# Mixture-of-experts stage: next expert's gate and up matmuls ahead of this one's turn and down, loads in that order, 8 instead of 10 experts with 128 rows

### What does this kernel compute?

```python
# D_MODEL 1024, SEQ 512, N_EXPERTS 32, TOP_K 2, D_EXPERT 512, DEPTH 2, all float32
h2 = rms_norm(x, norm2_g[l]).reshape(B * S, D)
experts, weights = hier_route(h2, ...)        # top-1 group of 4, then top-2 of its 8 experts
# rows sorted by expert (flat_e), each expert's rows xb, then
hid = jax.nn.silu(xb @ w_gate[e]) * (xb @ w_up[e])     # 1024 -> 512
y   = hid @ w_down[e]                                  # 512 -> 1024
x   = x + sum over the token's two experts of weight * y
```

### What does the change do?

Four things change. (1) TensorE's step for an expert is split in `inward` (gate and up of its windows) and `outward` (turn and down); `inward` of expert p+1 runs ahead of `outward` of expert p. ScalarE's work is split in the same way. (2) SyncE issues gate and up of expert p+1 ahead of down of expert p; what each load waits for is the same semaphore as before. (3) 8 experts have two windows instead of 10: 40 windows a layer, in four bodies of 10. (4) Between the layers ScalarE waits for the last stores and reports them (`y_all`, which the gather of the rows waits for) ahead of `first_chunks` of the next layer, not after it.

```diff
@@ -104,36 +104,38 @@
 OVER_SLOTS = (5, 3, 2)
 
 
-FIRST_BODY = ((2, 0), (2, 1), (1, 0), (1, 1), (2, 2), (1, 2), (2, 3), (1, 3))
-NEXT_BODY = ((2, 0), (1, 0), (1, 1), (1, 2), (2, 1), (1, 3), (1, 4), (1, 5))
+BODY = ((2, 0), (2, 1), (1, 0), (1, 1), (1, 2), (1, 3), (1, 4), (1, 5))
+LATER_BODY = ((2, 0), (1, 0), (1, 1), (1, 2), (2, 1), (1, 3), (1, 4), (1, 5))
 BODIES = NE // 8
-NDOUBLE = 4 + 2 * (BODIES - 1)
-NWIN = 12 + 10 * (BODIES - 1)
-
-
-def windows_before(j, p):
-
-    if isinstance(j, int):
-        return sum(n for n, _ in FIRST_BODY[:p])
-    return sum(n for n, _ in NEXT_BODY[:p])
+NDOUBLE = 2 * BODIES
+NWIN = 10 * BODIES
+
+
+def body(j):
+    return BODY if isinstance(j, int) and j == 0 else LATER_BODY
+
+
+def place(l, j, p):
+
+    n, i = body(j)[p]
+    at = sum(x for x, _ in body(j)[:p])
+    r = 2 * j + i if n == 2 else 6 * j + NDOUBLE + i
+    return n, slice(r, r + 1) if isinstance(r, int) else bass.ds(r, 1), 10 * j + (NWIN * l + at), at % 2
 
 
 def uses_before(l, j, p, w):
 
-    if isinstance(j, int):
-        return (NWIN * l + windows_before(j, p) + w) // 2
-    return 5 * j + (NWIN * l + 2 + windows_before(j, p) + w) // 2
-
-
-def place(l, j, p):
-
-    n, i = (FIRST_BODY if isinstance(j, int) else NEXT_BODY)[p]
-    at = windows_before(j, p)
-    if isinstance(j, int):
-        r = i if n == 2 else NDOUBLE + i
-        return n, slice(r, r + 1), NWIN * l + at, at % 2, 16 * (16 * l + p // 2 + 1)
-    r = (2 * j + 2 if n == 2 else 6 * j + NDOUBLE - 2) + i
-    return n, bass.ds(r, 1), 10 * j + (NWIN * l + 2 + at), at % 2, 64 * j + 16 * (16 * l + p // 2 + 1)
+    return 5 * j + (NWIN * l + sum(x for x, _ in body(j)[:p]) + w) // 2
+
+
+def arrived_at(l, j, p):
+
+    return 64 * j + 16 * (16 * l + p // 2 + 1)
+
+
+def last_of(j):
+
+    return j - 1, 7
 
 
 def dense_slot(l, j):
@@ -539,11 +541,12 @@
                     sp.wait_ge(*slot_free(l, s))
                     sp.dma_start(expert_view(k, s), expert_source(k, slice(p, p + 1))).then_inc(exp_loaded[s], 16)
 
-            def loads(j, p):
-                idx = place(l, j, p)[1]
+            def loads(j, p, ks):
+                _, idx, W, _ = place(l, j, p)
+                freed = W - body(j)[p - 1][0]
                 e = sp.value_load(eidx[0:1, idx], min_val=0, max_val=NE - 1)
-                freed = place(l, j, p)[2] - ((NEXT_BODY if not isinstance(j, int) or p < 2 else FIRST_BODY)[p - 1][0])
-                for k, s in enumerate(EXPERT_SLOTS[p % 2]):
+                for k in ks:
+                    s = EXPERT_SLOTS[p % 2][k]
                     sp.wait_ge(down_done if k == 2 else gu_done, 2 * freed)
                     sp.dma_start(expert_view(k, s), expert_source(k, bass.ds(e, 1))).then_inc(exp_loaded[s], 16)
 
@@ -551,10 +554,14 @@
                 first_loads(p)
             sp.wait_ge(ranks_ready, l + 1)
             for p in range(2, 8):
-                loads(0, p)
+                loads(0, p, (0, 1))
+                if p > 2:
+                    loads(0, p - 1, (2,))
             with sp.Fori(1, BODIES) as j:
                 for p in range(8):
-                    loads(j, p)
+                    loads(j, p, (0, 1))
+                    loads(*((j, p - 1) if p else last_of(j)), (2,))
+            loads(*last_of(BODIES), (2,))
 
             sp.wait_ge(tab_ready, l + 1)
             nov = sp.value_load(ovn[0:1, 0:1], min_val=0, max_val=MAXOV)
@@ -902,31 +909,39 @@
                 first.then_inc(done, 1)
                 last.then_inc(done, 1)
 
-            def position(j, p):
-                n, _, W, q0, arrived = place(l, j, p)
-                wg, wu, wd = EXPERT_SLOTS[p % 2]
-                pe.wait_ge(exp_loaded[wg], arrived)
-                pe.wait_ge(exp_loaded[wu], arrived)
+            def inward(j, p):
+                n, _, W, q0 = place(l, j, p)
+                wg, wu, _ = EXPERT_SLOTS[p % 2]
+                pe.wait_ge(exp_loaded[wg], arrived_at(l, j, p))
+                pe.wait_ge(exp_loaded[wu], arrived_at(l, j, p))
                 for w in range(n):
                     pe.wait_ge(xw_ready, W + w + 1)
                     wait(pe, hid_done, W + w - 1)
                     gate_up((q0 + w) % 2, wg, wu, gu_done)
+
+            def outward(j, p):
+                n, _, W, q0 = place(l, j, p)
+                wd = EXPERT_SLOTS[p % 2][2]
                 for w in range(n):
                     pe.wait_ge(hid_done, W + w + 1)
                     wait(pe, hidT_out, W + w - 1)
                     pe.sem_inc(turn_begun, 1)
                     turn_hidden((q0 + w) % 2, hid_turned)
-                pe.wait_ge(exp_loaded[wd], arrived)
+                pe.wait_ge(exp_loaded[wd], arrived_at(l, j, p))
                 for w in range(n):
                     pe.wait_ge(hidT_out, W + w + 1)
                     wait(pe, y_out, W + w - 1)
                     down((q0 + w) % 2, wd, down_done)
 
             for p in range(8):
-                position(0, p)
+                inward(0, p)
+                if p:
+                    outward(0, p - 1)
             with pe.Fori(1, BODIES) as j:
                 for p in range(8):
-                    position(j, p)
+                    inward(j, p)
+                    outward(*((j, p - 1) if p else last_of(j)))
+            outward(*last_of(BODIES))
 
             o, all_windows = ov[l], NWIN * (l + 1)
             pe.wait_ge(tab_ready, l + 1)
@@ -1213,13 +1228,16 @@
             def hidden_out(q, done):
                 act.activation(hidT[q][:], bank[2 + q][:, 0:4 * WIN].rearrange("p (f t) -> p f t", f=4), ACT.Copy).then_inc(done, 1)
 
-            def position(j, p):
-                n, idx, W, q0, _ = place(l, j, p)
-                e = act.value_load(eidx[0:1, idx], min_val=0, max_val=NE - 1)
+            def inward(j, p):
+                n, _, W, q0 = place(l, j, p)
                 for w in range(n):
                     act.wait_ge(gu_done, 2 * (W + w) + 2)
                     wait(act, hid_done, W + w - 1)
                     silu((q0 + w) % 2, silu_done)
+
+            def outward(j, p):
+                n, idx, W, q0 = place(l, j, p)
+                e = act.value_load(eidx[0:1, idx], min_val=0, max_val=NE - 1)
                 for w in range(n):
                     act.wait_ge(hid_turned, W + w + 1)
                     wait(act, down_done, 2 * (W + w) - 2)
@@ -1261,14 +1283,14 @@
                     for h in range(2):
                         act.dma_start(ybuf[bass.ds(row, WIN), h * 512:(h + 1) * 512],
                                       ysb[0][h * WIN:(h + 1) * WIN, :]).then_inc(o["store"], 16)
-            if l + 1 < DEPTH:
-
-                act.wait_ge(o["over"], 1)
-                first_chunks(l + 1)
             for q in range(2):
                 act.wait_ge(y_stored[q], 16 * all_windows)
             act.wait_ge(o["store"], 32 * nov + 32)
             act.sem_inc(y_all, 1)
+            if l + 1 < DEPTH:
+
+                act.wait_ge(o["over"], 1)
+                first_chunks(l + 1)
         squares("fin", TT, lambda t: xres[:, t, :], lambda t: act.wait_ge(combined, (DEPTH - 1) * TT + t + 1))
 
 
...
```

More of the change, by code:

```diff
@@ L1724, in products @@
             def products(j, p):
-                n, _, W, q0, _ = place(l, j, p)
+                n, _, W, q0 = place(l, j, p)
                 for w in range(n):
```

### Where does the old version spend its time?

The page is one execution under the profiler, slowest core; times in us unless marked ns, Lnnn a source line. Parts: engine busy times, 40 slices in busy tenths (PEclk is TensorE's granted clock), DMA queues, the critical chain, the costliest instruction groups (busy, mean ns, idle before and its releaser), DMA issues.

```text
span 2419.2 us, 30880 instructions
## 1 busy us (share of the span) xinstructions
PE 2128.5 (88%) x11532; PEld 1339.3 (55%) x11532; DVE 859.8 (36%) x1818; ACT 730.8 (30%) x1392; POOL 27.0 (1%) x31
## 2 busy tenths in 40 slices
PE   7999899999799998888769988999979998898892
PEld 5977766879633333333268776678776333333331
DVE  3566655454720000000075756543565000000002
ACT  2257466342311111111123655635332111111111
POOL 0000000000000000000010000000000000000001
PEclk9999999999799999999979999999979999999996
DMA  7284111115069899999832112121232899999994
GB/s 218 99 277 161 70 36 70 70 70 201 9 267 396 340 413 412 401 413 419 314 105 76 47 70 70 36 70 70 105 139 107 362 380 380 409 412 404 408 410 147
DMA packets 94937, 536.28 MB, mean 222 GB/s; under 512 B 21536, under 2 KB 23968, under 8 KB 69920
## 3 DMA queue, kind: packets, MB, share of 16 engines
q1 hardware_dynamic: 78448, 482.74, 49.9%
q0 software_dynamic: 2928, 29.89, 3.6%
q10 hardware_dynamic: 13440, 22.03, 2.5%
HBM read 510.51 MB, written 45.09 MB: 230 GB/s over the span
## 4 chain that ended last, share of the span: by engine, by line
PE 79%; DVE 10%; ACT 5%; issue 4%; DMA 1%; POOL 1%; ACTq 0%; DVEq 0%; POOLq 0%
PE bank L886 22%; PE bank L900 13%; PE bank L620 9%; PE bank L621 9%; PE bank L622 9%; PE bank L874 3%; PE bank L694 3%; PE bank L729 2%; DVE hid L1715 2%; PE bank L894 2%; ACT sg L1211 2%; ACT wH L1011 1%; PE bank L887 1%; PE bank L743 1%; PE bank L631 1%
## 5 line engine op out<-in xcount | busy, mean ns | idle before, releaser
L886 PE MATMUL bank<-ring,xw 128*64 128x512 f32 x1344 | 589.0, 593 | 4.4 <-DVE xw L1712 4.4
L887 PE MATMUL bank<-ring,xw 128*64 128x512 f32 x1344 | 589.0, 594 | 0.0
L1715 DVE TENSOR_TENSOR hid<-sg,bank 64x512 f32<-64x512 f32 x84 | 58.0, 692 | 931.0 <-ACT sg L1211 930.6
L886 PEld LDWEIGHTS bank<-ring,xw 128*64 128x64 f32 x1344 | 184.3, 137 | 364.7 <-issue 364.7
L900 PE MATMUL bank<-ring,hidT 128*64 128x512 f32 x672 | 334.3, 650 | 25.7 <-issue 25.7
L901 PE MATMUL bank<-ring,hidT 128*64 128x512 f32 x672 | 335.4, 651 | 0.0
L620 PE MATMUL bank<-wH,hH 128*128 128x256 f32 x832 | 240.5, 289 | 11.4 <-DVE hL L1325 5.3
L622 PE MATMUL bank<-wH,hL 128*128 128x256 f32 x832 | 237.3, 285 | 0.0
L621 PE MATMUL bank<-wL,hH 128*128 128x256 f32 x832 | 236.3, 284 | 0.0
L1211 ACT ACTIVATE sg<-bank 64x512 f32<-64x512 f32 x84 | 49.4, 588 | 527.5 <-PE bank L887 527.5
L900 PEld LDWEIGHTS bank<-ring,hidT 128*64 128x64 f32 x672 | 94.9, 150 | 204.2 <-issue 202.8
(11 more groups left out here) (253 smaller groups left out, 2893.8 us busy)
## 6 DMA issues: line engine op xcount, KB each, us to landing
ring<-in_w_exp_gate SPq DMA_DIRECT2D x64, 2048.0 KB, 9.2
ring<-in_w_exp_up SPq DMA_DIRECT2D x64, 2048.0 KB, 14.1
ring<-in_w_exp_down SPq DMA_DIRECT2D x64, 2048.0 KB, 12.2
ring<-in_w_in SPq DMA_DIRECT2D x22, 2048.0 KB, 7.9
ybuf<-ysb ACTq DMA_DIRECT2D x168, 128.0 KB, 8.4
ring<-in_w_out SPq DMA_DIRECT2D x4, 2048.0 KB, 8.0
ring<-in_w_mem_kv SPq DMA_DIRECT2D x2, 2048.0 KB, 12.9
ring<-in_w_up_a SPq DMA_DIRECT2D x2, 2048.0 KB, 30.5
```

The source lines that it names most:

```text
L886: first = pe.matmul(bank[q][0:WIN, :], xw[q][:, k, :], g[:, k, :], start=(k == 0), stop=(k == KT - 1))
L887: last = pe.matmul(bank[q][WIN:P, :], xw[q][:, k, :], u[:, k, :], start=(k == 0), stop=(k == KT - 1))
L1715: dve.tensor_tensor(hid[q][WIN:P, :], sg[q][WIN:P, :], bank[q][WIN:P, :], ALU.mult).then_inc(done, 1)
```

### How fast was the old version?

| what | before |
|---|---|
| median of 3 runs | 2422.81 us (2421.29 to 2423.27) |
| the profiled execution | 2421.09 us, span 2419.2 us |
| granted TensorE clock, mean | 0.947 |
| PE busy | 2128.5 us, 88% |
| gate and up, L886 and L887, each | 1344 matmuls, 589.0 us busy |
| down, L900 and L901, each | 672 matmuls, 335 us busy |
| idle of PE before the turn, L894 | 85.4 us, nearly all until VectorE's product (L1715) |
| idle of PE before down, L900 | 25.7 us |
| loads of gate, up, down | 64 each, 2048 KB; 9.2, 14.1 and 12.2 us from issue to landing (medians) |
| stores of y (`ybuf<-ysb`) | 168 of 128 KB |
| HBM | 510.51 MB read, 45.09 MB written |

### What did the forecast say?

It took loads and stores to bound the expert stages once TensorE's waits were hidden: 32 us in layer 0, 29 in layer 1, 3 for stores, about 64 off 2422.8, some 6 given back: 2365 us, range 2347 to 2402.

### What happened to the run time?

New time over old: 0.9699, so faster.

| | before | after |
|---|---|---|
| median | 2423.04 us (2421.29 to 2424.32, 4 runs) | 2350.99 us (2346.43 to 2351.43, 4 runs) |
| ratio to before | | 0.9699, 95% interval 0.9682 to 0.9716 |
| profiled span | 2419.2 us | 2348.9 us |
| windows of 64 rows | 84 (1344 gate matmuls / 16) | 80 (1280 / 16): no overflow window |
| layer 0, first load into a freed slot to start of last eviction | 676.85 to 1203.34: 526.5 us | 677.22 to 1165.57: 488.4 us |

The whole difference of 70.3 us between the spans lies in the two expert stages: 38.1 us in layer 0, 32.3 us in layer 1. The dense half between them and the hand-over of the rows are the same within a microsecond.

A forecast was written before the change was run, and what follows sets the result against it.

The forecast's parts named there:

- TensorE then meets the loads; count the bytes, not the waits: Expert stages: gain is not the summed 150 us; 198.7 MB of loads and stores at 411 to 415 GB/s take about 482 us.
- The stagger hides nearly all of TensorE's waits: TensorE in the expert stages: nearly all of 85.4 + 25.7 us of waiting for product and hidT, over both layers, is hidden.
- In steady state the DMA engines are already full, share 1.00 at 415 GB/s: Expert stage in steady state, kernel before: all 16 DMA engines full at 415 GB/s, TensorE busy 52.8 of 60 us.
- Some 5 us of idle DMA at the start: Start of the expert stage: fourth expert's gate and up wait for the second's two windows, leaving DMA idle some 5 us.
- After the last load only a turn and a down remain, 7 us: End of layer 0's expert stage: after the last load, near 1164 us, 7 us remain, against 16 before.
- Reporting the stores ahead of two copies saves 3 us: Between the layers: reporting the last stores ahead of the two copies that end at 1210.3 us saves 3 us once.
- Some 6 us given back for gaps and a lower clock: Whole kernel: some 6 us taken off the forecast gain of about 64 us, for gaps and a lower clock.
- Overflow if ranks 9 and 10 hold over 64 rows: Both layers: four extra windows with fresh loads, about 28 us each, cost 112 us, giving about 2470 us; slower had 0.10.

### Why was the prediction right, and which of its terms were off?

**The main cause.** Before, TensorE's serial chain set the expert stages: for each expert, gate and up, then a wait for silu and product, the turn, a wait for the copy, down. Halving the bytes of the loads in that kernel left layer 0's expert stage at 526.5 us, exactly as it was. Running the next expert's gate and up inside that wait takes the wait away (85.4 us of TensorE's idle time before the turn became 0.0). With the stagger and 40 windows instead of 42, and half the bytes, the stage took 457 us, so that is what TensorE needs. With all the bytes it takes 488, as the loads of 30 experts now set it. Of the 69.6 us by which TensorE's need fell, the wait accounts for 43 (half of 85.4) and two windows at 10.3 us each for 21; as an estimate, the 6 us left are what faster down matmuls gave, less a longer wait before them. The stagger with its load order alone, with ten experts of two windows (doubles), gave 2368.0 us (54.8 less); eight experts of two windows instead of ten, without the stagger, gave 2383.1 us (39.7 less); both gave 2351.0 us (72 less, each against its own runs of the kernel before). The sum is not reached because the loads are the new limit.

**"TensorE then meets the loads; count the bytes, not the waits": right.** The prediction sized the gain by 198.7 MB of loads and stores instead of the 150 us of wait and matmul removed. It forecast 2365 us with a range of 2347 to 2402; measured were 2351. By stage it forecast 32 and 29 us; the traces show 38.1 and 32.3. That it came this near is partly luck: in layer 0 a term that was 18 us too large met two that were 13 us too small, as told below.

**"The stagger hides nearly all of TensorE's waits", 85.4 us for the product and 25.7 us for the copy of the turned rows: right for the first, wrong for the second.** The wait before the turn went to 0.0, the wait before down rose to 37.6 us, as turn, copy and down of an expert still follow one another. It did not cost time here, since the loads set the stage.

**"In steady state the DMA engines are already full, share 1.00 at 415 GB/s": wrong.** This reading gave the rate of 411 to 415 GB/s. The kernel before with half the bytes kept the length of its stage, so the loads were not the limit: TensorE was setting the pace. From 840 to 1150 us it asked for 401 to 424 GB/s, by stretch, at shares of 0.96 to 1.01, so only a few per cent were left, and in some stretches none. With the queue never empty the rate is 420 to 430 GB/s, mostly 425 to 429. At 428 the 198.7 MB take 464 us, not 482: 18 us a layer too many in the sum. The Trainium skill, page "DMA: Bandwidth & Descriptors", section "Where 436 GB/s comes from", puts the ceiling of the fabric at 435 GB/s; the 428 to 430 of this trace lie 1 to 2% below it, so the trace agrees. The same section has the HBM side, about 358 GB/s, bind for transfers between HBM and SBUF; the loads here, with one core in use, ran at 428 for hundreds of us, so there the measurement decides.

**"Some 5 us of idle DMA at the start": too small.** The mechanism was right: the fourth expert's gate and up wait until the second expert's two windows are done (issued at 697.17 us). But between 677 and 700 us 4.8 MB were moved (13 us at 325 GB/s and 10 us at 54) where 428 GB/s would have moved 9.8: 12 us lost, where 5 were forecast. 677 + 464 + 12 = 1153 us, and the DMA share falls from 1.01 to 0.40 after 1152 us.

**"After the last load only a turn and a down remain, 7 us": too small.** From about 1153 us to the start of the last eviction at 1165.6 it was 12.6 us. The last expert's gate and up began only when `up` landed, at 1146.2 us, and ended at 1153.65. By the staggered order the turn and down of the expert before come next (to 1158.55, 4.9 us), and only then the last turn and down; this is what the term left out. Between those two TensorE also waited 2.70 us for the copy of the last hidden rows, which ScalarE makes only after the eviction and two stores of the expert before. The 18 us too many in the loads, less 7 at the start and 5.6 here, are the 5.4 us by which the last eviction came ahead of the 1171 us forecast.

**"Reporting the stores ahead of two copies saves 3 us": wrong, it saved nothing.** With the two copies put back ahead of the report the kernel took 2349.3 us, against 2351.0, with overlapping intervals, and the gather began 8.2 us after the last eviction either way. The term left out that the last stores must have landed: in the changed kernel the last store took 5.76 us, with the next layer's loads going out since 1158.59 us, and ended at 1172.7; the gather began at 1173.8, 8.2 us after the last eviction started, against 7.9 before. With the copies put back they ended at 1171.88 us and the store at 1171.94.

**"Some 6 us given back for gaps and a lower clock": not needed.** The granted clock was 0.950 on average, against 0.947 before, and in layer 0 the loads ran without a gap from 700 us on. Layer 0 gave 6 us more than forecast, layer 1 3 us more, and the 6 given back less the 3 of the stores another 3: 12 of the 14 us between 2365 and 2351.

**"Overflow if ranks 9 and 10 hold over 64 rows": did not happen.** 1280 gate matmuls are exactly 80 windows.

**A condition that the prediction took for granted: the order of the loads.** With the whole change but gate, up and down of an expert issued together as before, the kernel took 2521.9 us, 171 more than with the order changed and 99 more than before any change. SyncE waits at the head of its queue: a down load that waits for a down slot holds back gate and up of the next expert, whose slots are free. The stagger puts each down behind the next gate and up, so that blocked head now costs the prefetch: all 257.0 us of SyncE's waiting in a stretch of 300 us were for down, and the DMA share was 0.85 over layer 0's stage, at times 0.81. The waits are not the whole loss: TensorE's idle time before gate and up grew by 116 us (59.8 to 175.4), and gate and up were busy 56 us longer (580.9 to 637.3), as they now follow longer waits at a lower clock; after one wait of 5.7 us the granted clock was 0.50 for 5.6 us. In the kernel before, the same order did no harm: there TensorE finished an expert's down ahead of the next gate and up, so the slots came free in that order, and halving the bytes changed nothing. The Trainium skill, page "DMA: Bandwidth & Descriptors", in the section "Anatomy of one DMA — SWDGE (gpsimd) path", says that a wait on a semaphore happens on the issuing sequencer ahead of dispatch and not in the DMA engines; SyncE's wait of 257.0 us for TensorE agrees with it.

### What carries over to other kernels?

A DMA share of 0.96 to 1.01 beside a busy TensorE doesn't tell which of them sets the pace: halve the bytes and see whether the stage moves, or compare the rate with a stretch in which the queue surely never ran dry. When a pipeline is staggered, put the loads of an in-order queue in the order in which their slots come free and their data are used; with the old order the same change lost 99 us instead of gaining 72. Gains that run into the same new limit don't add: 54.8 and 39.7 us became 72.

### What did the runs show of the hardware?

- The mean busy share of the DMA engines hardly moved between 415 GB/s (1.00) and 428 GB/s (1.01), so it hid 3% of room that the rate in GB/s showed.
- The same 2 MB loads had median landing times of 13.5 to 18.4 us where the queue stayed full (420 to 430 GB/s), and of 9.2 to 14.1 us in the kernel before (387 GB/s over layer 0's expert stage): the longer landing time went with a full queue, not with slower loads.
- The granted clock over layer 0's expert stage was 0.98 with TensorE waiting for loads, 0.96 before, with its many short waits for the product, and 0.93 with the load order undone and its long waits. The matmuls right behind the idle time are the slow ones. Down's took 650 ns on average before and 655 with only the windows cut, both behind the wait for the product, and 594 to 602 in the staggered kernels: the whole change, the one with ten doubles, the one with the load order undone and the one with half the bytes. Gate and up's took 593 ns before, 610 in the whole change, 658 with the load order undone, and 596 with half the bytes, where the wait for loads was gone.
